# Values of all pairs as seven products of half blocks

## What was changed

The 512x1024 by 1024x1024 product of the values is taken as two by two half blocks (256 rows, 512 of the inner dimension, 512 columns), and formed from seven products of such blocks instead of eight. Four of the seven (5, 3, 6, 7) have a sum or difference of row blocks as their first operand, four (5, 6, 7, 4) have a sum of weight blocks as their second. The weight sums are made by loads that add to what lies in SBUF, issued by GpSimd. There are now 14 units of weights, of 12 matmuls each, in the order of products 1, 2, 5, 3, 6, 7, 4. Products 1 and 2 are summed in the same banks (0 and 1), after a copy of product 1. VectorE makes the row sums out of the turned rows, and joins the products into the rows of the values. The clearing of two low parts by GpSimd moves behind the values. The new buffers lie in parts of `xs`, `work`, `late` and `yT`, and a few small tables move within `work`. Cut to its core:

```diff
-VALUES = 8
+VALUE_ORDER = (1, 2, 5, 3, 6, 7, 4)
+VALUES = 2 * len(VALUE_ORDER)
+VALUE_BLOCK = {1: (0, 0), 5: (0, 1), 6: (1, 1), 4: (1, 0), 3: (1, 1), 7: (0, 1), 2: (1, 0)}
+VALUE_ADDED = (5, 6, 4, 7)
+VALUE_RAW = {1: (2, 3), 5: (2, 3), 6: (2, 3), 4: (2, 3), 2: (0, 1), 3: (4, 5), 7: (4, 5)}
+VALUE_BANK = {1: (0, 1), 2: (0, 1), 5: (2, 3), 3: (0, 1), 6: (4, 5), 7: (6, 7), 4: (2, 3)}
+VALUE_SUM = {5: 0, 3: 1, 6: 2, 7: 3}
...
+    return (n - VALUES) % SLOTS
...
+        low_kept = part(0, 1024).rearrange("p (k c) -> p k c", k=4)
+        corner_kept = xs[:, 0, :].rearrange("p (r c) -> p r c", r=2)
+        value_gs = xs[:, 1, :].rearrange("p (r c) -> p r c", r=2)
...
             load_values(2)
             load_values(3)
+            sp.wait_ge(raw_added[raw_slot_of(5)], 16)
+            load_values(6)
+            load_values(7)
...
-            for low in (klA, klR):
-                nc.gpsimd.memset(low.bitcast(F32), 0.0).then_inc(low_cleared, 1)
...
+            def add_values(n):
+                c, before = raw_slot_of(n), before_in_slot(n)
+                pool.wait_ge(raw_loaded[c], 16 * loads_of_slot(n))
+                pool.wait_ge(lo_sem(before), lo_count(before))
+                pool.dma_start(value_raw(n).rearrange("p (k n) -> p k n", n=DMIX), value_block(n),
+                               accum_op=ALU.add).then_inc(raw_added[c], 16)
             x_rstd(0)
             x_rstd(1)
             split_lo(0)
+            add_values(4)
             x_rstd(2)
+            add_values(5)
             x_rstd(3)
+            for n in range(6, VALUES):
+                if is_added(n):
+                    add_values(n)
+            pool.wait_ge(unit_done, VALUES)
+            for low in (klA, klR):
+                nc.gpsimd.memset(low.bitcast(F32), 0.0).then_inc(low_cleared, 1)
+            pool.wait_ge(low_cleared, 2)
...
-                    if t == 3:
-                        pe.wait_ge(h_lo, 2)
+                    if t in (2, 3):
+                        pe.wait_ge(h_lo, 2 * t - 2)
+                        pe.wait_ge(v_kept, 2 * t - 2)
...
-                        pe.wait_ge(v_rows, ST)
+                        pe.wait_ge(v_rows, 2)
...
-            def value_rows(n, t, p):
...
+            def value_rows(n, r, m):
+                _, p, g = unit_of(n)
+                c = slot_of(n)
                 for kk in range(2):
...
+                    cols = slice(kk * DMIX, kk * DMIX + DMIX)
+                    if p in VALUE_SUM:
+                        k, rows = 2 * g + kk, slice(r * P, r * P + P)
+                        hi, lo = sum_block(p, 0)[:, k, rows], sum_block(p, 1)[:, k, rows]
+                    else:
+                        k, t = (0 if p == 1 else 4) + 2 * g + kk, r + (2 if p == 4 else 0)
+                        rows = slice((ST - 1 - t) * P, (ST - t) * P)
+                        hi, lo = hT[:, 0, k, rows], hT[:, 1, k, rows]
+                    ins = three(bank[VALUE_BANK[p][r]][:], hi, lo, ws[:, c, 0, cols], ws[:, c, 1, cols], m,
+                                p != 2 and g == 0 and m == 0 and kk == 0, g == 1 and m == 1 and kk == 1, p == 2)
                 return ins
+            def value_unit(n, r):
+                for m in (0, 2, 1):
+                    ins = value_rows(n, r, m)
+                if r == 1:
+                    ins.then_inc(unit_done, 1)
+                elif n % 2:
+                    ins.then_inc(v_first, 1)
             pe.wait_ge(ident_set, 2)
             pe.wait_ge(flip_set, 2)
             warm(2)
             turn_rows(1)
...
+            pe.wait_ge(w_hi, 1)
+            for r in range(2):
+                pe.wait_ge(h_hi, 2 * r + 1)
+                value_rows(0, r, 0)
+                pe.wait_ge(h_lo, 2 * r + 1)
+                value_rows(0, r, 2)
+            pe.wait_ge(lo_sem(0), lo_count(0))
+            value_rows(0, 0, 1)
+            value_rows(0, 1, 1).then_inc(unit_done, 1)
+            pe.wait_ge(w_lo, lo_count(1))
+            value_unit(1, 0)
+            value_unit(1, 1)
+            for n in range(2, VALUES):
+                _, p, g = unit_of(n)
+                if n == 2:
+                    turn_rows(2)
+                pe.wait_ge(w_lo, lo_count(n))
+                if p == 2:
+                    pe.wait_ge(h_lo, 4)
+                if p in VALUE_SUM:
+                    pe.wait_ge(s_lo, (5, 3, 6, 7).index(p) + 1)
+                if p == 6:
+                    pe.wait_ge(h_lo, 6)
+                if p in (7, 4):
+                    pe.wait_ge(h_lo, 8)
+                for r in range(2):
+                    if p == 2 and g == 0:
+                        pe.wait_ge(v_copied, r + 1)
+                    if p == 3 and g == 0:
+                        pe.wait_ge(v_corner, r + 1)
+                    if p == 4 and g == 0:
+                        pe.wait_ge(v_g, r + 1)
+                    value_unit(n, r)
+                if n == 2:
+                    turn_rows(3)
...
             def tables():
+                pe.wait_ge(v_rows, 6)
...
+                if t in (2, 3):
+                    act.wait_ge(s_sum, 3 * t - 2)
...
+            def value_hi(n):
+                c, rc = slot_of(n), raw_slot_of(n)
+                if is_added(n):
+                    act.wait_ge(raw_added[rc], 16 * adds_of_slot(n))
+                else:
+                    act.wait_ge(raw_loaded[rc], 16 * loads_of_slot(n))
+                if freed_at(n):
+                    act.wait_ge(unit_done, freed_at(n))
+                nc.scalar.activation(ws[:, c, 0, :], value_raw(n), ACT.Copy).then_inc(w_hi, 1)
+            def keep_rows(t):
+                for half in range(2):
+                    act.wait_ge(h_lo, 2 * t + half + 1)
+                    nc.scalar.activation(hF[:, 4 * half:4 * half + 4, t * P:(t + 1) * P],
+                                         bank[H_BANK[t][half]][:].rearrange("p (k c) -> p k c", k=4),
+                                         ACT.Copy).then_inc(v_kept, 1)
+            def keep_low(r):
+                act.wait_ge(h_turned, 2 * (2 + r) + 2)
+                nc.scalar.activation(low_kept[:, :, r * P:(r + 1) * P],
+                                     bank[H_BANK[2 + r][0]][:].rearrange("p (k c) -> p k c", k=4), ACT.Copy).then_inc(v_low, 1)
+            def product_wait(p, r):
+                at = VALUE_ORDER.index(p) + 1
+                act.wait_ge(unit_done, 2 * at) if r else act.wait_ge(v_first, at)
+            def first_copy_of_values(r):
+                product_wait(1, r)
+                nc.scalar.activation(corner_kept[:, r, :], bank[VALUE_BANK[1][r]][:], ACT.Copy).then_inc(v_copied, 1)
+            def corner(r):
+                product_wait(2, r)
+                nc.scalar.activation(vA_rows[:, ST - 1 - r, :], bank[VALUE_BANK[2][r]][:], ACT.Copy).then_inc(v_corner, 1)
+            def fifth_hi(r):
+                act.wait_ge(s_sum, r + 1)
+                here = slice(r * P, r * P + P)
+                nc.scalar.activation(sum_block(5, 0)[:, :, here], tF[VALUE_SUM[5]][:, :, here], ACT.Copy).then_inc(s_hi, 1)
+            def sum_hi(p):
+                act.wait_ge(s_sum, 8)
+                nc.scalar.activation(sum_block(p, 0), tF[VALUE_SUM[p]], ACT.Copy).then_inc(s_hi, 1)
             x_in(0)
             x_in(1)
-            split_hi(0)
             h_evacuate(0)
+            value_hi(0)
             h_evacuate(1)
-            split_hi(1)
+            value_hi(1)
+            keep_rows(0)
             x_in(2)
+            keep_rows(1)
             x_in(3)
-            split_hi(2)
+            value_hi(2)
+            first_copy_of_values(0)
+            first_copy_of_values(1)
+            value_hi(3)
+            keep_low(0)
+            value_hi(4)
+            fifth_hi(0)
+            keep_low(1)
+            fifth_hi(1)
+            value_hi(5)
+            value_hi(6)
             h_evacuate(2)
+            corner(0)
+            corner(1)
+            sum_hi(3)
+            sum_hi(6)
+            value_hi(7)
             h_evacuate(3)
-            for n in range(3, VALUES):
-                split_hi(n)
-            value_copies(0)
+            sum_hi(7)
+            value_hi(8)
+            value_hi(9)
+            value_hi(10)
+            value_hi(11)
+            value_hi(12)
+            value_hi(13)
...
+            def turned_rows(r):
+                return [bank[b][:].rearrange("p (k c) -> p k c", k=4) for b in H_BANK[2 + r]]
+            def fifth_sum(r):
+                here = slice(r * P, r * P + P)
+                _, second = turned_rows(r)
+                dve.wait_ge(h_turned, 2 * (2 + r) + 2)
+                dve.wait_ge(v_low, r + 1)
+                nc.vector.tensor_tensor(tF[0][:, :, here], second, low_kept[:, :, here], ALU.subtract).then_inc(s_sum, 1)
+            def other_sums(r):
+                here = slice(r * P, r * P + P)
+                first, second = turned_rows(r)
+                dve.wait_ge(v_kept, 2 * r + 2)
```

(148 more changed lines are left out.)

4 lines of the change are left out of this document (removed).

## The program it belongs to

```python
h = rmsnorm(x, norm_mix_pre[l])
proj = jnp.einsum('bsd,dn->bsn', h, w_in[l])          # 512x1024 by 1024x3584
qa, ka, va, qr, kr, vr, gr = jnp.split(proj, ...)     # 512 columns each
ya = moba_attention(heads(qa), heads(ka), heads(va), rel_bias)
yr = retention(heads(qr), heads(kr), heads(vr), gr)
y = jnp.concatenate([ya, yr], axis=-1) @ w_out[l]     # then the residual, and a gated FFN
```

## Baseline

| | |
|---|---|
| median of 3 runs | 612.88 us (612.45 to 613.14) |
| the profiled execution's own time | 612.64 us |
| its span | 610.8 us |
| PE (TensorE matmul) busy | 601.1 us, 98% |
| DVE (VectorE) busy | 465.9 us, 76% |
| ACT (ScalarE) busy | 359.8 us, 59% |
| POOL (GpSimd) busy | 146.0 us, 24% |
| granted TensorE clock | 0.998 of full speed |

### One profiled run, no edit

The page is one execution under the profiler, slowest core; times in us unless marked ns, Lnnn a source line. Parts: engine busy times, 40 slices in busy tenths (PEclk is TensorE's granted clock), DMA queues, the critical chain, the costliest instruction groups (busy, mean ns, idle before and its releaser), DMA issues.

```text
span 610.8 us, 9406 instructions
## 1 busy us (share of the span) xinstructions
PE 601.1 (98%) x3614; PEld 524.1 (86%) x3614; DVE 465.9 (76%) x662; ACT 359.8 (59%) x563; POOL 146.0 (24%) x147
## 2 busy tenths in 40 slices
PE   8999999999999999999999999999999999999996
PEld 8888787787777868899999999999999988777884
DVE  4530377597696976888956689888999899999886
ACT  5432375575656844674834566666667656776561
POOL 4100231131331302421021231223123222432213
PEclk9999999999999999999999999999999999999999
DMA  8552423323323068680497988998899879997933
GB/s 318 175 147 60 140 69 106 102 69 104 104 70 104 34 207 275 203 244 4 104 215 126 188 174 150 217 196 171 148 223 194 171 139 184 164 221 180 229 113 137
DMA packets 81936, 94.40 MB, mean 155 GB/s; under 512 B 3082, under 2 KB 64186, under 8 KB 81891
## 3 DMA queue, kind: packets, MB, share of 16 engines
q0 software_dynamic: 26352, 35.15, 33.9%
q1 hardware_dynamic: 55538, 58.64, 29.4%
HBM read 91.66 MB, written 2.12 MB: 154 GB/s over the span
## 4 chain that ended last, share of the span: by engine, by line
PE 81%; DVE 13%; issue 2%; ACT 2%; POOL 0%; DVEq 0%; POOLq 0%; ACTq 0%
PE bank L710 72%; DVE ws L2000 4%; PE bank L786 2%; PE bank L843 2%; PE bank L739 1%; PE bank L721 1%; PE bank L831 1%; DVE hT L1973 1%; PE bank L775 1%; PE bank L774 1%; PE bank L821 1%; PE bank L820 1%; DVE yT L1973 1%; DVE work L1871 1%; DVE work L1990 1%
## 5 line engine op out<-in xcount | busy, mean ns | idle before, releaser
L710 PE MATMUL bank<-hT,ws 128*128 128x256 f32 (+1 forms) x1416 | 246.8, 329 | 0.2 <-DVE hT L1589 0.2
L710 PEld LDWEIGHTS bank<-hT,ws 128*128 128x128 f32 x1416 | 207.8, 190 | 21.8 <-issue 0.9
L710 PE MATMUL bank<-yT,ws 128*128 128x256 f32 x864 | 106.8, 283 | 0.0
L710 PEld LDWEIGHTS bank<-yT,ws 128*128 128x128 f32 x864 | 105.2, 192 | 0.2
L710 PE MATMUL bank<-ws,hT 128*128 128x512 f32 x432 | 100.4, 391 | 0.3 <-DVE ws L2000 0.3
L710 PEld LDWEIGHTS bank<-ws,hT 128*128 128x128 f32 x432 | 80.5, 188 | 17.9 <-DVE ws L2000 1.2
L710 PE MATMUL bank<-ws,yT 128*128 128x512 f32 x366 | 87.7, 394 | 0.3
L1571 DVE TENSOR_TENSOR ws<-raw,ws 128x1024 fp32r<-128x1024 f32 x47 | 58.8, 1252 | 30.3 <-ACT ws L1138 29.7
L710 PEld LDWEIGHTS bank<-ws,yT 128*128 128x128 f32 x366 | 67.3, 188 | 16.2 <-issue 1.9
L1409 ACT ACTIVATE ws<-raw 128x1024 fp32r<-128x1024 f32 x46 | 48.7, 1060 | 45.8 <-PE bank L710 45.7
L1138 ACT ACTIVATE ws<-raw 128x1024 fp32r<-128x1024 f32 x48 | 50.4, 1056 | 30.8 <-PE bank L710 26.6
(11 more groups left out here) (170 smaller groups left out, 766.0 us busy)
## 6 DMA issues: line engine op xcount, KB each, us to landing
raw<-in_w_in_dram SPq DMA_DIRECT2D x28, 512.0 KB, 3.8
raw<-in_w_up_dram POOLq DMA_DIRECT2D x27, 512.0 KB, 6.3
raw<-in_w_up_dram SPq DMA_DIRECT2D x23, 512.0 KB, 5.8
raw<-in_w_out_dram SPq DMA_DIRECT2D x16, 512.0 KB, 4.7
late<-in_w_up_dram SPq DMA_DIRECT2D x12, 512.0 KB, 6.6
raw<-in_w_down_dram POOLq DMA_DIRECT2D x12, 512.0 KB, 7.8
late<-in_w_up_dram POOLq DMA_DIRECT2D x9, 512.0 KB, 5.9
raw<-in_w_down_dram SPq DMA_DIRECT2D x9, 512.0 KB, 4.4
```

The lines of the kernel that those rows point to most:

```text
L710: return nc.tensor.matmul(dst, st, mv, start=start, stop=stop, skip_group_check=onto)
```

## Timing with the edit

Slower: a run takes 0.51% more time than it did.

The changed kernel takes 615.83 us (615.23 to 616.31), the kernel before takes 612.54 us beside it: a ratio of 1.0051, 95% interval 1.0037 to 1.0064. It is slower by 3.3 us. TensorE is busy for less time than before (598.0 against 601.1 us) in a longer span (614.0 against 610.8 us).

The account below looks back on a forecast made before the run. The prediction took TensorE to bound the kernel where the change acts; -5.5 + 1.2 + 2 + 4 + 0.5 gave +2.2 us, hence 615.1 us, range 610.5 to 618.0 us.

Parts of the forecast that it names:

- What the saved matmuls are worth: In the values: 24 of the 192 matmuls, all on the path, go at 0.229 us each, 5.5 us less.
- The start: At product 1: its high part waits behind the first evacuation, then POOL's low part follows; start slips by about 1.2 us.
- Product 2: First unit of that product: its high and low part wait behind ACT's new copies of rows, about 2 us.
- Product 5: Before that product: difference, six sums, low part and ACT copies take 6.7 us, 2.7 us covered; TensorE idles about 4 us.
- The first added transfer: Early in the values: the added load may hold ACT about 0.5 us more.
- Later products: After the fifth product: covered, as a unit takes 2.7 us on TensorE, its split 1.06 on ACT and 1.26 on DVE.
- The rest of the kernel: After the values: dense on TensorE, so it passes the shift of +2.2 us on to the end.

## Looking back

### Why the kernel became slower, and where the prediction held

The prediction was 615.1 us, with a range of 610.5 to 618.0 us, and a chance of 0.63 for slower; 615.83 us was measured. Where the numbers below compare stretches of a timeline, they count from the first turn of rows on TensorE. It starts between 9.2 and 10.5 us in the eight profiled executions, ahead of what the experiments varied, and why it moves is not shown. So kernel times that differ by less than about 1 us say little of the values by themselves.

**Main cause.** The eighth of the value matmuls that is saved, 24 of 192, is worth 5.5 us, and TensorE gave it back by standing still. It waits 4.3 us (about 27.2 to 31.56 us) before product 5, the first whose operand is a difference of rows. VectorE makes six further sums of 128x512 for later products, 4.1 us together, between that difference and its low part; about 3.1 us of them fall into the wait. From 1.3 us behind the idle stretch the granted clock is at 0.50 for 3.4 us, which costs about 1.7 us more. With the gap filled by 13 small matmuls, and all waits left as they were, the clock stayed full and the kernel took 614.36 us in place of 615.83 us. Wait and clock, 6.0 us, already exceed the 5.5 us saved. The other 2.3 us of loss lie at the start and before product 2; they are read from the trace alone, and no run tested them.

**It is VectorE's amount of work at that place, not its order.** With product 5's low parts put ahead of the six sums the kernel took 615.45 us: product 5 started early and product 3 waited 2.9 us instead. With product 3's loads issued earlier on top of that it took 615.47 us, and product 3 waited 2.93 us. After the difference, at 26.2 us in the changed kernel, VectorE has six sums and four low parts (two operands, two units of weights) to make before product 3 can start: 6 x 0.69 + 4 x 1.22 = 9.0 us. TensorE has the last 1.0 us of product 2 and the 5.5 us of product 5 to cover them. By this estimate at least 2.5 us of idle time follow in either order. In the two reordered kernels they were 4.9 us (1.0 before product 5, 3.2 before product 3, 0.7 before its second unit): VectorE itself stood 0.70 and 1.12 us for ScalarE's copies of high parts, which lie between its sums and its low parts. Nor can product 3's own sum simply go first: as the kernel is written it is made out of the other two, one behind the other.

**A second chain lies right beneath.** With the six sums one column wide (three of the four row sums left out) the kernel still took 614.59 us: ScalarE stood 2.3 us for product 3's first load of weights, which is held back until the second added transfer has landed, and its copies behind that came late by as much; product 3 waited 2.4 us. With narrow sums and these loads one transfer earlier it took 612.07 us, ratio 0.9991 (0.9982 to 1.0001). So with both chains out of the way 3.7 us come back: within the interval the whole loss of 3.3 us. From the first turn of rows to the end of the values that kernel took 46.8 us, the changed one 50.7 us and the one before 47.7 us. Narrow sums alone brought back about 1.0 us by the kernel's time (0.0017 of 612.6, with intervals that overlap) and 0.5 us by that stretch of the timeline (50.2 us); the earlier loads, with the whole sums and product 5's low parts first, nothing. The kernel with narrow sums leaves out three of the four row sums, so it shows where the time lies and is no faster way to the same values.

**What the saved matmuls are worth.** The prediction took 0.229 us a matmul and 5.5 us in all. The trace after bears this out, with 0.227 us and 5.46 us.

**The start.** It said that product 1 would slip by about 1.2 us, since its high part stands behind the first evacuation on ScalarE and GpSimd's low part behind that. The slip is 0.6 us before the first matmul and 1.2 us within product 1: 1.8 us. Within product 1 TensorE waits 0.7 us for that low part of 2.41 us, which half as many matmuls cover, and 0.6 us for the normed rows of tile 2, a wait that the prediction did not have here. They came late because ScalarE squares these rows behind its new copies (done at 16.55 us, before the change at 15.00 us), and GpSimd then makes their norm behind the issue of the first added transfer, which ends at 17.15 us.

**Product 2.** It put about 2 us on the first unit's wait behind ScalarE's new copies of rows. This term was mis-sized: 0.5 us, since the turn of tile 2 came at 19.44 us and the low part was ready at 20.8 us, about when the turn was through. The border to the term before is not sharp: with plain loads the turn came 0.4 us sooner and product 2 no sooner. Both terms together were put at 3.2 us, and 2.3 us were measured.

**Product 5.** It named the chain (difference, six sums, low part, with copies by ScalarE on the way), 6.7 us long, and an idle time of about 4 us. Measured are 6.6 us, from 24.79 to 31.43 us, and 4.3 us. The second of the two copies lies under the sums and costs nothing, and the sum in the prediction had counted only one.

**The first added transfer.** It put 0.5 us on ScalarE waiting for it. ScalarE waited 0.22 us (before its split at 22.14 us), and nothing of that wait reached TensorE; with all eight added transfers as plain loads the kernel took 615.69 us.

**Later products.** It called them covered. In the changed kernel they are, as the timeline shows no idle stretch within the 120 matmuls from product 5 on, but only because the gap before product 5 gave the other engines time: once product 5 started earlier, product 3 waited 2.4 to 2.9 us.

**The clock was left out.** The sum held the clock at full through the gap. The step to half clock is the largest term that it lacked, 1.7 us, and it offset what was put too high on product 2. The sum was +2.2 us, the time +3.3 us. That it came so near is in part luck: 2.0 us too much (product 2, the added transfer) stand against 2.9 us too little (clock 1.7, start 0.6, product 5 0.3, the late 0.3).

**The rest of the kernel.** That it passes the shift on is right: up to 489 us the matmuls stand 2.86 us late, and 0.3 us are added near the end. It is not dense on TensorE throughout: between 530 and 560 us nearly all of the chain that ended last in the kernel before is VectorE's, and 4.7% of it TensorE's.

What stays open is how much of the gap a kernel with whole sums could avoid, by giving some of the sums to another engine or another place in the order; no such kernel was run.

### What to carry to other kernels

Fewer matmuls on the bounding engine pay only if what prepares them fits under the matmuls that are left: for the stage of the change, write down when each operand is ready, engine by engine, in the order of its queue. Where the chain of waits shows one engine, look for the next one that would hold the same product before expecting its length back; here taking one away moved the gap to the next product. And price a gap on TensorE with its clock: an idle stretch of 4.3 us cost 1.7 us more behind it. Before giving a small difference to one stage, compare the length of that stage in both timelines, as the start alone moved by over 1 us here.

### What the runs showed of the hardware

The clock behind an idle stretch is not the same in every run of similar gaps. The changed kernel, idle for 4.3 us, granted 0.993 to 0.996 over the span in all five timed runs. With product 5's low parts ahead of the six sums, the profiled run had gaps of 2.90 and 0.45 us and no half clock there (0.999 over the span, 615.34 us), while two others of the same kernel had 0.995 (615.8 and 615.18 us). With narrow sums a wait of 2.37 us was followed by half clock (0.59 from 36 to 40 us). The profile's idle figure alone did not tell which. Nor does the fall come at a fixed distance: behind the 4.3 us gap of the changed kernel product 5 ran at full clock for 1.3 us first, and behind the same gap of the kernel with plain loads it was at 0.50 from its start (31.50 to 34.80 us).

A transfer of 512 KB that adds to SBUF took longer than a plain one from the same queue: 7.2 against 4.1 us from issue to landing at the median of eight, and 1.20 against 0.72 us of GpSimd for most issues. None of it lay on the path, and the kernel's time did not show it (615.83 against 615.69 us). The added transfers are issued by GpSimd; the Trainium skill (DMA: Bandwidth & Descriptors, SWDGE vs HWDGE vs iDMA) says that accumulating during a DMA goes through GpSimd only. The trace shows all of them on its queue.
